# Memory keys and values projected first, and attention scores issued one step ahead

## What was changed

The memory is loaded, squared and normalised ahead of x, and its keys' weights go to ring slot 4, which holds no other load at that time. Jobs 0 and 1 (keys) come on TensorE after the sums of squares and before the first w_mod unit; job 2 (values) comes after the third unit and job 3 after the fourth. The loads of the values' weights stand ahead of the fourth w_mod unit in the queue. The results lie in another place until GpSimd copies them. The modulation of x and ctx is cut in two halves of four chunks, the first of which waits for three w_mod units only. In both attention loops TensorE issues the scores of step a + 1 before the rest of step a, VectorE takes maxima before the normalisation of the step before, and ScalarE computes exponentials before the copies of transposes. The w_mod units of the first loop now stand in steps 5 to 12.

```diff
-FIRST = [blocks("w_mod", 512 * u, 512) for u in range(4)]
+KEYS = blocks("w_mem_kv_2", 0, 512)
+FIRST = [blocks("w_mod", 512 * u, 512) for u in range(3)]
+U_KV = len(FIRST)
+FIRST += [blocks("w_mem_kv_2", 512, 512), blocks("w_mod", 512 * 3, 512)]
 U_IN = len(FIRST)
 FIRST += [blocks("w_in", 512 * u, 512) for u in range(4)] + [blocks("w_in", 2048, 256)]
-U_KV = len(FIRST)
-FIRST += [blocks("w_mem_kv_2", 0, 256), blocks("w_mem_kv_2", 512, 512)]
 U_MOD2 = len(FIRST)
...
 FIRST += [blocks("w_out", 512 * u, 512) for u in range(2)]
-U_KV2 = len(FIRST)
-FIRST += [blocks("w_mem_kv_2", 256, 256)]
 U_MOE = len(FIRST)
+U_MOD = (0, 1, 2, U_KV + 1) + tuple(range(U_MOD2, U_OUT))
 V_IN = 0
...
+            sp.dma_start(memT, io["memT"]).then_inc(mem_in, 16)
             sp.dma_start(xT, io["xT"]).then_inc(x_in, 16)
             sp.dma_start(hx[:, :, T:2 * T], io["ctxT"]).then_inc(ctx_in, 16)
+            sp.dma_start(ring[:, SLOT_KEYS, :], keys).then_inc(slot_full[SLOT_KEYS], 16)
             for u, src in enumerate(first):
-                if u == U_IN + 4:
-                    sp.dma_start(memT, io["memT"]).then_inc(mem_in, 16)
                 load(u, unit_dst(u % RING1, src), src)
...
             nc.gpsimd.memset(b_gu, 0.0).then_inc(bgu_zero, 1)
+            pool.wait_ge(proj_mm, len(JOBS))
+            pool.wait_ge(kv_act, 4)
+            nc.gpsimd.tensor_copy(k_me, k_me1).then_inc(kv_moved, 1)
+            nc.gpsimd.tensor_copy(v_me, v_me1).then_inc(kv_moved, 1)
...
             pe.wait_ge(ones_set, 2)
-            sum_squares(NORM1, sq, 7, 2 * T)
+            sum_squares(NORM_MEM, sq_m, 7, T)
+            sum_squares(NORM1, sq, 6, 2 * T)
             def ada_rows(n, bank):
-                u = n if n < 4 else U_MOD2 + n - 4
+                u = U_MOD[n]
                 w = slot(u % RING1, KC)
...
+            def memory_job(n):
+                kind, i = KV_JOBS[n]
+                at = SLOT_KEYS if kind == "k" else U_KV % RING1
+                w = slot(at, KC)
+                if n == 0:
+                    pe.wait_ge(mem_set, KC)
+                if n >= 2:
+                    pe.wait_ge(kv_act, n - 1)
+                pe.wait_ge(slot_full[at], 16)
+                if kind == "k":
+                    for c in range(2):
+                        for k in range(KC):
+                            last = mm(ps[:, i, T * c:T * c + T], w[:, k, P * (2 * i + c):P * (2 * i + c) + P], memT[:, k, :],
+                                      k == 0, k == KC - 1)
+                else:
+                    for k in range(KC):
+                        last = mm(ps[:, i, :], memT[:, k, P * i:P * i + P], w[:, k, :], k == 0, k == KC - 1)
+                last.then_inc(kv_mm, 1)
+            memory_job(0)
+            memory_job(1)
             pe.wait_ge(cs_set, 1)
-            for n in range(4):
+            for n in range(3):
                 ada_rows(n, 5)
                 ada_turn(n, COL_BANKS[n])
+            memory_job(2)
+            ada_rows(3, 5)
+            ada_turn(3, COL_BANKS[3])
+            memory_job(3)
...
                 name, i = JOBS[n]
+                if n < 2:
+                    pe.wait_ge(kv_act, n + 3)
                 if n >= 2:
...
                            buckets[0:33, 512 * g:512 * g + 512], True, True).then_inc(brow_mm, 1)
-                if MEM_JOB < n <= MEM_JOB + 4:
-                    k = 2 * (n - MEM_JOB - 1)
-                    pe.wait_ge(brow_set, 2)
-                    sum_squares(NORM_MEM, sq_m, 7, T, k, k + 2)
...
-            def memory_job(n):
-                kind, i, u, bank = KV_JOBS[n]
-                w = slot(u % RING1, KC) if kind == "v" else ring[:, u % RING1, 0:2048].rearrange("p (k n) -> p k n", k=KC)
-                if n == 0:
-                    pe.wait_ge(mem_set, KC)
-                    pe.wait_ge(proj_dve, len(ROPED))
-                    pe.wait_ge(proj_act, len(COPIED))
-                if n == 2:
-                    pe.wait_ge(kv_act, 1)
-                pe.wait_ge(slot_full[u % RING1], filled(u))
-                if kind == "k":
-                    for c in range(2):
-                        for k in range(KC):
-                            last = mm(ps[:, bank, T * c:T * c + T], w[:, k, P * c:P * c + P], memT[:, k, :],
-                                      k == 0, k == KC - 1)
-                else:
-                    for k in range(KC):
-                        last = mm(ps[:, bank, :], memT[:, k, P * i:P * i + P], w[:, k, :], k == 0, k == KC - 1)
-                last.then_inc(kv_mm, 1)
+            scores(0)
             for a in range(N_AT + 2):
-                if a < N_AT:
-                    scores(a)
+                if a + 1 < N_AT:
+                    scores(a + 1)
                 if EARLY + a < len(JOBS):
                     project(EARLY + a)
-                if kv_at(a) is not None:
-                    memory_job(kv_at(a))
                 if 1 <= a <= N_AT:
...
                     if a == ADA_STEP:
-                        pe.wait_ge(kv_act, 3)
+                        pe.wait_ge(proj_dve, len(ROPED))
+                        pe.wait_ge(proj_act, len(COPIED))
                     ada_rows(ada_at(a), 1)
...
             sum_squares(NORM2, sq2, 2, T)
-            memory_job(3)
             for t in range(TT):
...
             pe.wait_ge(root_set, NORM_MIX + 1)
+            scores_c(0)
             for a in range(N_C + 2):
-                if a < N_C:
-                    scores_c(a)
+                if a + 1 < N_C:
+                    scores_c(a + 1)
                 if c_filler(a) is not None:
...
             load_table(ACT.Sqrt)
+            act.wait_ge(mem_in, 16)
+            for k in range(KC):
+                square(NORM_MEM, k, sq_m[:, k % 2], memT[:, k])
+            root(NORM_MEM, 7)
             act.wait_ge(x_in, 16)
...
                 if k >= 2:
-                    act.wait_ge(sq_used, k - 1)
+                    act.wait_ge(sq_used, KC * NORM1 + k - 1)
                 A(sq[:, k % 2, 0:T], xT[:, k], ACT.Square)
...
             load_table(ACT.Sqrt)
-            act.wait_ge(sq_used, KC)
-            A(rope1, ps[:, 7, :], ACT.Sqrt, bias=eps[:, 0:1], scale=1.0 / D).then_inc(root_set, 1)
+            act.wait_ge(sq_used, KC * (NORM1 + 1))
+            A(rope1, ps[:, 6, :], ACT.Sqrt, bias=eps[:, 0:1], scale=1.0 / D).then_inc(root_set, 1)
+            def copy_memory(n):
+                act.wait_ge(kv_mm, n + 1)
+                kind, i = KV_JOBS[n]
+                if kind == "k":
+                    A(k_me1[:, 2 * i:2 * i + 2], ps[:, i, :].rearrange("p (a b) -> p a b", a=2), ACT.Copy).then_inc(kv_act, 1)
+                else:
+                    A(v_me1[:, i], ps[:, i, :], ACT.Copy).then_inc(kv_act, 1)
...
-            for n in range(4):
+            copy_memory(0)
+            copy_memory(1)
+            for n in range(3):
                 ada_copy(n, 5)
...
-            split_hi1(0)
-            for k in range(KC):
+            def normed_hi(k):
...
+            for k in range(KC // 2):
+                normed_hi(k)
+            copy_memory(2)
+            ada_copy(3, 5)
+            split_hi1(0)
+            for k in range(KC // 2, KC):
+                normed_hi(k)
+            copy_memory(3)
             for p in range(1, HI_PARTS):
...
                               bias=negm[:, b, c:c + 1]).then_inc(sinkexp_set, 1)
+                if ADA_STEP <= a <= N_AT:
+                    copy_turn("p", a - 1)
                 if ada_at(a) is not None:
...
-            for k in range(3):
+            for n in range(3):
+                ada_columns(n, COL_BANKS[n])
+            scales(0)
+            for half in range(2):
+                for k in range(KC // 2):
+                    modulated(k, half)
+            for k in range(KC // 2):
+                normed_lo(k, 0)
+            ada_columns(3, COL_BANKS[3])
+            scales(1)
+            for k in range(KC // 2, KC):
                 modulated(k, 0)
             split_lo1(0)
-            for k in range(KC):
+            for k in range(KC // 2, KC):
                 normed_lo(k, 0)
-                if k + 3 < KC:
-                    modulated(k + 3, 0)
             split_lo1(1)
-            for k in range(KC):
+            for k in range(KC // 2, KC):
                 modulated(k, 1)
...
             for a in range(N_AT + 1):
+                if a < N_AT:
+                    maxima(a)
                 if a >= 1:
                     normalise(a - 1)
-                if a < N_AT:
-                    maxima(a)
                 if a == 0:
...
             for a in range(N_C + 1):
+                if a < N_C:
+                    maxima_c(a)
                 if a >= 1:
                     normalise_c(a - 1)
-                if a < N_C:
-                    maxima_c(a)
                 if c_filler(a) is not None:
```

More of the change, by code:

```diff
@@ L53 @@
 SLOT_C = (4, 2, 3, 0, 1)
+SLOT_KEYS = 4
 PART = 1024
@@ L76 @@
 AT_SQ, AT_R, AT_SH, AT_T1 = 16384, 17408, 17920, 18432
```

(63 more changed lines are left out.)

## What the kernel has to compute

```python
x = first_block(x, c, ctx, ...)          # adaln (12 units of w_mod), attention A and B, w_out, 32 experts
x = second_block(x, mem, ...)

# in second_block; it does not depend on x:
kv_me = rmsnorm_2(mem, norm_mem) @ w_mem_kv      # 256x1024 @ 1024x1024
k_me, v_me = kv_me[..., :512], kv_me[..., 512:]
...
s = einsum('bshd,bmhd->bhsm', q, k_me) * (1.0 / sqrt(128))
o_me = einsum('bhsm,bmhd->bshd', softmax(s), v_me)
```

## Where the time went without the edit

| | |
|---|---|
| time, median of 3 runs | 1714.64 us (1713.03 to 1720.98) |
| profiled execution, its own time | 1714.07 us |
| its span | 1712.3 us |
| TensorE (PE) busy | 1593.6 us, 93% of the span |
| TensorE weight loads (PEld) busy | 982.3 us, 57% |
| VectorE (DVE) busy | 544.3 us, 32% |
| ScalarE (ACT) busy | 442.7 us, 26% |
| GpSimd (POOL) busy | 7.3 us |
| the chain that ended last | PE 58%, DMA 34%, DVE 4%, ACT 2% |
| mean granted TensorE clock | 0.981 |

### One profiled run, no edit

The page is one execution under the profiler, slowest core; times in us unless marked ns, Lnnn a source line. Parts: engine busy times, 40 slices in busy tenths (PEclk is TensorE's granted clock), DMA queues, the critical chain, the costliest instruction groups (busy, mean ns, idle before and its releaser), DMA issues.

```text
span 1712.3 us, 23738 instructions
## 1 busy us (share of the span) xinstructions
PE 1593.6 (93%) x10016; PEld 982.3 (57%) x10016; DVE 544.3 (32%) x1090; ACT 442.7 (26%) x854; POOL 7.3 (0%) x16
## 2 busy tenths in 40 slices
PE   5999999999999999999999999998799989899997
PEld 3786676443333343334333433333399978789997
DVE  3754513110101011010101010101355564468863
ACT  3434523010101010011101100000445552455642
POOL 0000000000000000000000000000000100000000
PEclk9999998999999999999999999999899989999999
DMA  9325853999999999999999999999634524425420
GB/s 394 150 91 210 330 173 111 422 437 433 429 429 436 433 429 432 435 432 429 432 435 432 429 433 435 431 429 433 294 123 149 185 99 148 148 99 197 170 102 25
DMA packets 27432, 524.79 MB, mean 306 GB/s; under 512 B 2931, under 2 KB 7027, under 8 KB 7492
## 3 DMA queue, kind: packets, MB, share of 16 engines
q1 hardware_dynamic: 24368, 519.06, 72.9%
q10 hardware_dynamic: 2484, 3.19, 0.7%
q0 software_dynamic: 512, 1.57, 0.4%
HBM read 522.72 MB, written 1.08 MB: 306 GB/s over the span
## 4 chain that ended last, share of the span: by engine, by line
PE 58%; DMA 34%; DVE 4%; ACT 2%; issue 1%; SPq 0%; ACTq 0%; DVEq 0%
PE ps L584 57%; DMA ring<-in_w_down 33%; DMA ring<-in_first 1%; DMA arena<-in_ctxT 1%; DVE mx L1710 1%; PE ps L1065 0%; ACT arena L1306 0%; PE ps L712 0%; DVE arena L1612 0%; DVE nrm L1609 0%; ACT w_high L1435 0%; DVE ring_r L1630 0%; DVE hx_lo L1637 0%; DVE arena L1643 0%; DVE arena L1940 0%
## 5 line engine op out<-in xcount | busy, mean ns | idle before, releaser
L584 PE MATMUL ps<-ring,arena 128*64 128x512 f32 (+1 forms) x3872 | 722.6, 534 | 45.6 <-DMA ring<-in_w_down 31.1
L584 PEld LDWEIGHTS ps<-ring,arena 128*64 128x64 f32 (+1 forms) x3872 | 240.9, 133 | 479.0 <-issue 403.9
L584 PE MATMUL ps<-arena_r,w_high 128*128 128x256 f32 x1840 | 340.4, 287 | 10.2 <-DVE arena_r L1920 9.4
L584 PEld LDWEIGHTS ps<-arena_r,w_high 128*128 128x128 f32 x1840 | 290.6, 194 | 15.1 <-issue 12.8
L584 PE MATMUL ps<-arena 64*128 64x256 f32 (+7 forms) x1780 | 264.9, 382 | 6.3 <-DVE arena L1823 1.6
L584 PE MATMUL ps<-arena_r,ring_r 128*128 128x256 f32 x920 | 262.1, 285 | 0.0
L1847 DVE TENSOR_SCALAR arena<-ps 128x512 f32<-128x512 f32 x32 | 22.1, 692 | 716.2 <-PE ps L584 716.2
L584 PEld LDWEIGHTS ps<-arena 64*128 64x128 f32 (+3 forms) x1780 | 169.1, 178 | 111.5 <-issue 98.1
L584 PEld LDWEIGHTS ps<-arena_r,ring_r 128*128 128x128 f32 x920 | 178.6, 194 | 0.0
L1894 DVE TENSOR_TENSOR ring_r<-ring,w_high 128x1024 fp32r<-128x1024 f32 x120 | 142.0, 1221 | 86.0 <-ACT w_high L1435 86.0
L1435 ACT ACTIVATE w_high<-ring 128x1024 fp32r<-128x1024 f32 x120 | 120.6, 1050 | 26.4 <-PE ps L584 26.4
(11 more groups left out here) (205 smaller groups left out, 1061.9 us busy)
## 6 DMA issues: line engine op xcount, KB each, us to landing
ring<-in_w_gate_up SPq DMA_DIRECT2D x64, 4096.0 KB, 20.8
ring<-in_w_down SPq DMA_DIRECT2D x32, 4096.0 KB, 19.7
ring<-in_second SPq DMA_DIRECT2D x32, 2048.0 KB, 8.1
ring<-in_first SPq DMA_DIRECT2D x19, 2048.0 KB, 9.5
ring<-in_first SPq DMA_DIRECT2D x3, 1024.0 KB, 4.9
ring<-in_second SPq DMA_DIRECT2D x2, 1024.0 KB, 5.2
small<-in_small ACTq DMA_DIRECT2D x1, 1024.5 KB, 8.1
arena<-in_xT SPq DMA_DIRECT2D x1, 1024.0 KB, 7.9
```

The source lines that it names most:

```text
L584: return nc.tensor.matmul(out_, lhsT, rhs, start=start, stop=stop, **kw)
```

## A guess before measuring

TensorE was taken to set the end, except at the start (DMA, norms, modulation) and in loop steps without fillers (softmax chain). +18 - 3.5 - 21 - 4 - 4 = -14.5 us gave 1700 us, range 1690 to 1711.

## Measured

The edit cost 0.69% of the run time.

The kernel after takes 1726.38 us (median of 8 runs, 1725.08 to 1731.05) against 1715.18 us for the kernel before (median of 8 runs, 1713.03 to 1720.98): 11.2 us more, ratio 1.0069, 95% interval 1.0059 to 1.0080. (The ratios are those on record; they differ from the quotients of the medians by up to 0.1%.) The forecast was 1700 us, with a range up to 1711 us.

What follows compares the result with a forecast made beforehand.

Steps and rivals of the forecast that it cites:

- 18 us more at the start: Up to the third projection: 32 us of moved work, 14 us filling idle time, so it starts 18 us later, at 75 us.
- 3.5 us for sums of squares: Behind the third projection's start: the memory's sums of squares, moved to the start, are gone there, minus 3.5 us by estimate.
- 21 us less in the first attention loop: Steps 5 to 15: with w_mod units three steps earlier and scores ahead, 62 us in place of 83, minus 21.
- 4 us less ahead of the router: Ahead of the router: the fourth memory job leaves 11.1 us of the chain, but the norm then shows; minus 4 us.
- 4 us less in the second loop: Second loop: steps without fillers lie in 27.0 us with TensorE busy for 22.6; minus 4 us.
- the three jobs: First loop, steps 5 to 7: three memory jobs filled 21.4 of 27.2 us, time taken as saved when they move.
- the softmax chain: Attention loops: claimed to bound the steps without fillers, where TensorE does not set the end; no separate size given.
- 14 of the 23 idle us: Start, before 57.1 us: TensorE was idle for 23 us, of which the moved work was expected to fill 14.
- The order of loads: Start: 5 MB more loads, 13 us, and the fourth w_mod unit loaded only after two memory jobs keep idle time unfilled.
- The strongest way to the other side: Start: late w_mod unit and serial tail bound it, no idle time filled, 32 us added; 1718 us; no own chance given.

## Looking back

### Why the prediction was wrong

The prediction summed 18 us more at the start, 3.5 us for sums of squares that leave the projections, 21 us less in the first attention loop, 4 us less ahead of the router and 4 us less in the second loop, which made 1700 us. Measured were 1726.4 us, 11.2 us above the 1715.2 us before, outside the range of 1690 to 1711 us.

**The main cause.** The memory jobs were moved out of places where they covered waits, and the waits stayed. With seven eighths of their matmuls left out (25 us of TensorE work), the kernel before became only 7.8 us faster, and the kernel after 15.5 us: the same work costs twice as much at the start as it did in its old places. The vacated loop did not shrink, because VectorE works through its instructions in program order and waits there for the norm of the head outputs, ahead of the maxima and the normalisation that TensorE needs. With that norm one step later, and nothing else changed, the kernel took 1709.7 us, 16.7 us less. A wait of the same kind at the start was worth another 8.9 us. In the terms of the sum, in the traces: +26.7 us at the start, -3.4 for the sums of squares, -5.4 in the first loop, -0.7 ahead of the router, -4.9 in the second loop and -1.2 behind it, for which the sum had no term, make 11.1 us (without the 5.9 us of the first experts, which were slower in the profiled run of the kernel after alone).

**The first loop: forecast -21 us, measured -5.4 us (118.6 to 113.1). This is the step that failed.** I took the three jobs as fully on the path, since TensorE was never idle in steps 5 to 7, and let the scores issued ahead fill the rest. A busy TensorE says that the jobs filled the time, and not that the time goes with them. With the jobs cut where they had stood, steps 5 to 7 shrank by only 8.1 us for 18.7 us of work, and TensorE waited 7.9 us there, most of it for VectorE. VectorE's own idle time in the kernel before pointed to this, 7.50 us before the sum of squares of the head outputs in step 5 and 3.03 us before the use of its root in step 6, but it overstates it: with the jobs cut the first was 3.63 us, as the first job had itself held up the product that this norm reads. From the transposes of step 5 to the end of the loop it took 76.1 us before, with TensorE busy for 69.5, and 76.0 us after with 57.3. The waits did not only stay. All waits of VectorE for the head norm, over the two times that the loop has it, made 17.3 us before, 13.3 us with the jobs cut, 22.3 us after, and 13.8 us after with the old order in the loop, so the new order lengthened them. The waits of TensorE for normalised probabilities made 16.0 us in the kernel after; with the head norm later they made 2.0 us (VectorE's made 1.9 us), and the loop took 98.7 us. That is 19.9 us less than in the kernel before, close to the 21 of the forecast, so the room was there and an instruction order stood in front of it.

**Issuing ahead: assumed to remove the softmax chain from the steps without fillers, worth nothing measurable here.** With the old order put back in the first loop alone, the loop took 110.6 us in place of 113.1, and the kernel 1727.8 us with an interval that covers the kernel after. Scores that are ready early don't help while the engine that reads them waits for something else.

**The start: forecast +18 us, measured +26.7 us.** The forecast let the moved work fill 14 of the 23 idle us; it filled 4.5, as TensorE's idle time up to the third projection went from 57.1 - 33.8 = 23.3 to 83.8 - 65.0 = 18.8 us. The forecast missed that VectorE waits 15.7 us for the sigmoid of the condition vector, which ScalarE computes behind all squares of x and ctx, while the root of the memory's norm had been ready since 16 us. TensorE waited 5.6 us for the memory, and the two jobs behind took 16.3 us in place of 14.3 at a lower clock. With the memory's norm ahead of that product the third projection started 8.1 us earlier, at 75.7 us. The forecast had put it at 75 us, but two misses cancel there: even then TensorE had 28.7 us more work up to this point and not 32 (it was busy for 62.5 us in place of 33.8), and 10.1 idle us were filled and not 14. The order of loads, which the forecast named as the bound, comes up only with the jobs cut.

**Ahead of the router: forecast -4 us, measured -0.7 us (50.8 to 50.1).** The job had stood beside the norm on ScalarE and VectorE. Without it the norm did show, as a wait of 3.42 us, but the router's 32 matmuls behind that wait took 7.04 us, where they had taken 3.65 us directly behind the job. Cutting the job in its old place gained nothing either (51.3 us), with a granted clock of 0.87 over the stretch where it had been 0.97.

**What held, in part by luck.** The 3.5 us of sums of squares, an estimate without a row behind it, measured 3.4 (+26.7 at the third projection, +23.3 at the first scores). The second loop gave 4.9 us for the 4 forecast (157.3 to 152.4), but not in the way forecast, which was to fill idle time of TensorE in the steps without fillers: over the loop this fell by only 0.8 us, from 4.76 to 3.93. The other 4.1 us are the same 1176 matmuls in 148.5 us of busy time in place of 152.5, at a granted clock of 1.00 in place of 0.97. No run put the old order back in this loop alone, so that the new order made this gain is argued from the two traces and not shown. The strongest way to the other side that the forecast named put 32 us on the start, more than the 26.7 measured, but still gave the loop its 21 us, and so came to 1718 us, too low as well.

With both waits moved the kernel took 1703.3 us, 11.2 us less than the kernel before and 23.1 us less than the kernel after. So two waits in VectorE's order cost 23.1 us. That the memory's place at the start is the better one is not shown by this: the head norm was never moved in the kernel before, where TensorE waited 3.1 us for normalised probabilities, so a part of the gain may be had there too.

The Trainium skill, page Perfetto Trace Analysis, section Optimization Strategies under "Optimizing DMA Performance", says that when the matmul engine is idle, waiting for others, one should optimize the engines that block the critical path. The traces here agree and add a case: VectorE was busy for only 36.1 of the 76.0 us of the loop; it was not slow, it waited.

What was not tried is the old order in the first loop with the head norm moved. So whether issuing ahead pays once that wait is gone is open.

### What to carry to other kernels

Before a filler is moved away, look at the idle time of the other engines in the same stretch: a wait of theirs that falls inside the filler is likely to be the next bound. Take off what the filler itself causes (of VectorE's 7.5 us here, 3.6 were left with the filler cut). Cutting the filler's matmuls where they stand measures what they are worth (7.8 of 25 us here). When work is moved, read each in-order engine's instructions around its new place and ask what each wait holds up that is already ready. Issuing ahead on one engine brought nothing here while the engine that consumes the result was itself waiting for something else.

### What the runs showed of the hardware

The granted clock made idle time cost more than its length. Directly behind waits of 4.10 and 3.60 us of TensorE, the 64 matmuls of one w_mod unit took 3.56 and 3.52 us; in step 5, behind 0.22 us, they took 1.96 us. The ratio, 1.8, is near that of the two levels, 2.4 and 1.2 GHz. The router's 32 matmuls took 7.04 us behind a wait of 3.42 us and 3.65 us without one. From the transposes of step 5 to the end of the first loop, 76 us in both kernels, the clock was 0.93 after, 0.98 before. Both repairs gained more than the waits that they removed: 8.1 us at the third projection for a wait of 5.6, and 14.4 us in the loop for waits that shrank by 14.0 while one of 2.9 came up. In the first the two memory jobs behind the wait took 16.28 us at a clock of 0.88, and 13.98 us at 1.00 once the wait was gone. The Trainium skill, page TensorE: Matmul & The Clock Gate, section Why this matters for your kernels, advises against idle gaps of TensorE between bursts of matmuls, since its clock falls after them; the traces agree (3.56 and 3.52 us behind the waits, 1.96 us without one).

The head norm's root costs ScalarE two table loads, at 1.28 us each (kernel after, step 6):

```profile
182.14 1.28 ACT L1326 ACT_TABLE_LOAD   x1
183.43 0.21 ACT L1326 ACTIVATE oss<-oss 128x4 f32<-128x4 f32 x1
183.66 1.28 ACT L1314 ACT_TABLE_LOAD   x1
```

The Trainium skill, page ScalarE: Activation LUTs, section What ACT_TABLE_LOAD costs, has about 1283 ns for the load itself, which the trace bears out, and about 1380 ns more for a drain at every switch of sets, which it does not: the root starts 0.01 us behind the first load, and the second load 0.02 us behind the root. The first of the two loads, for a root of 4 numbers per partition, is a piece of the chain that ended last in the kernel after, so it lay on the path; the second ended at 184.94 us, 1.0 us before the exponentials that needed it could start.
